# Softmax sums issued three steps behind their scores in a hybrid attention layer

### What is the reference?

```python
h = _rmsnorm(x, pre_norm[layer])
parts = jnp.split(h @ w_in[layer], split_at, axis=-1)
# A: dilated sliding-window attention, 3 groups of 8 heads of 64,
#    (window, dilation) = (128,1), (512,4), (2048,16)
for g, (window, dilation) in enumerate(DIL_CONFIGS):
    o, l = _dilated_attention(q, k, v, dilation, (window // 2) // dilation)
out_a = ...            # group outputs weighted by softmax over their log-sum-exps
# B: attention over an 8 x 16 neighbourhood in a 32 x 64 grid, 8 heads of 64, relative bias
out_b = _merge_heads(_neighbourhood_attention(..., na_rpb[layer]))
# C: cross-attention into 256 memory tokens, 4 heads of 128
out_c = _merge_heads(_cross_attention(...))
y = (gates[:, :, 0] * ((out_a * jax.nn.silu(g_a)) @ w_branch_a[layer])
     + gates[:, :, 1] * ((out_b * jax.nn.silu(g_b)) @ w_branch_b[layer])
     + gates[:, :, 2] * ((out_c * jax.nn.silu(g_c)) @ w_branch_c[layer]))
y = y @ w_out[layer]
x = x + _rmsnorm(y, post_norm[layer])
```

### Which lines change?

The sums of a step are issued one step later: where two steps were pending after a step's scores, three are now. The number of `pt` buffers stays four. The three steps still pending at the end of the attention are issued ahead of merges 2, 3 and 4, where two were issued ahead of merges 2 and 3.

```diff
@@ -655,7 +655,7 @@
         s_part, pv_part, nslots, n_pv = att_items(w)
         done = 0
         for n in range(nslots):
-            drain_pv(1)
+            drain_pv(2)
             mask = s_part(n)
             pend_pv.append(lambda n=n: pv_part(n))
             goal = (n + 1) * len(dense) // nslots
@@ -845,8 +845,8 @@
                 for b in range(3):
                     n = P.count("mg")
                     P.count("mb")
-                    if n in (2, 3):
-                        drain_pv(3 - n)
+                    if n in (2, 3, 4):
+                        drain_pv(4 - n)
                     if n == 8:
                         P.add("wbload")
                     if n == 16:
```

### What does the profiler show before the change?

The page is one execution under the profiler, slowest core; times in us unless marked ns, Lnnn a source line. Parts: engine busy times, 40 slices in busy tenths (PEclk is TensorE's granted clock), DMA queues, the critical chain, the costliest instruction groups (busy, mean ns, idle before and its releaser), DMA issues.

```text
span 1033.9 us, 17830 instructions; the slowest of 8 cores (1028.6 to 1033.9 us)
## 1 busy us (share of the span) xinstructions
PE 949.6 (92%) x6160; PEld 476.4 (46%) x6160; DVE 424.6 (41%) x635; ACT 486.6 (47%) x736; POOL 214.6 (21%) x190
## 2 busy tenths in 40 slices
PE   3588999999999999899999779899899999999997
PEld 2353566655566655434343323333344444444443
DVE  3443235555433554343433345464222222222377
ACT  4464664444565445465666446555122222222343
POOL 0200010100220001221021223233544343333200
PEclk9899999999999999999999989999999999999999
DMA  8995243516434244753235742426564045020195
GB/s 208 290 130 92 72 64 55 83 38 108 79 68 73 52 93 62 149 90 71 48 60 77 122 67 32 53 33 72 80 126 62 1 48 76 1 41 2 76 309 205
DMA packets 93655, 89.62 MB, mean 87 GB/s; under 512 B 16256, under 2 KB 79744, under 8 KB 92928
## 3 DMA queue, kind: packets, MB, share of 16 engines
q0 software_dynamic: 55200, 30.41, 23.4%
q1 hardware_dynamic: 38368, 58.07, 22.7%
HBM read 100.71 MB, written 8.55 MB: 106 GB/s over the span
## 4 chain that ended last, share of the span: by engine, by line
PE 72%; DMA 15%; DVE 3%; issue 3%; SPq 3%; ACT 3%; POOL 1%; DVEq 0%; ACTq 0%; POOLq 0%
PE psall L933 25%; PE psall L1026 14%; PE psall L911 8%; PE psall L1038 7%; PE psall L1052 5%; PE psall L960 4%; DMA ring<-w_in 3%; DMA cB<-arena 3%; DMA scr_f<-cB 3%; DMA arena<-scr_f 3%; PE psall L986 2%; PE psall L946 2%; PE psall L971 1%; DMA arena<-arena 1%; ACT pt L1126 1%
## 5 line engine op out<-in xcount | busy, mean ns | idle before, releaser
L933 PE MATMUL psall<-hT,ring 128*128 128x512 bf16 x1536 | 361.9, 384 | 10.7 <-DMA ring<-w_in 8.0
L933 PEld LDWEIGHTS psall<-hT,ring 128*128 128x128 bf16 x1536 | 141.7, 98 | 185.7 <-issue 34.7
L1126 ACT ACTIVATE pt<-psall 128x1024 bf16<-128x1024 f32 (+3 forms) x176 | 167.7, 953 | 40.9 <-PE psall L946 20.0
L1026 PE MATMUL psall<-hT,ring 128*128 128x512 bf16 x768 | 182.6, 381 | 0.0
L1155 ACT ACTIVATE arena<-psall,mb_sb 128x512 f32<-128x512 f32 x96 | 66.0, 687 | 185.1 <-PE psall L1026 185.1
L1276 DVE TENSOR_TENSOR arena<-psall,arena 128x512 f32<-128x512 f32 x96 | 66.1, 691 | 177.3 <-PE psall L1038 161.0
L1104 ACT ACTIVATE arena<-psall 128x512 bf16<-128x512 f32 x128 | 76.4, 597 | 114.3 <-PE psall L933 114.3
L911 PE MATMUL psall<-ring,hT 128*128 128x256 bf16 x1024 | 124.6, 277 | 0.0
L1026 PEld LDWEIGHTS psall<-hT,ring 128*128 128x128 bf16 x768 | 75.4, 98 | 91.7 <-issue 2.1
L911 PEld LDWEIGHTS psall<-ring,hT 128*128 128x128 bf16 x1024 | 105.3, 115 | 14.6 <-issue 4.6
L1311 POOL DMA_DIRECT2D ring<-w_in x44 | 39.3, 895 | 322.4 <-PE psall L933 205.5
(11 more groups left out here) (90 smaller groups left out, 856.0 us busy)
## 6 DMA issues: line engine op xcount, KB each, us to landing
ring<-w_in POOLq DMA_DIRECT2D x44, 512.0 KB, 7.5
out<-hT SPq DMA_DIRECT2D x16, 512.0 KB, 4.3
arena<-arena SPq DMA_DIRECT2D x96, 64.0 KB, 2.7
accn<-x SPq DMA_DIRECT2D x8, 512.0 KB, 10.8
accd<-x SPq DMA_DIRECT2D x8, 512.0 KB, 9.7
accd<-scr_a SPq DMA_DIRECT2D x8, 512.0 KB, 5.8
arena<-scr_f SPq DMA_DIRECT2D x32, 128.0 KB, 2.9
arena<-scr_f SPq DMA_DIRECT2D x16, 256.0 KB, 5.7
```

The lines of the kernel that those rows point to most:

```text
L933: m = e.matmul(o, lhsT=wv[:, c, col:col + 128], rhs=hT[:, c, j["tb"] * 512:(j["tb"] + 1) * 512], start=(c == 0), stop=(c == 7))
L1026: m = e.matmul(bank(b0), lhsT=wv[:, c, a["nc4"] % 2 * 128:a["nc4"] % 2 * 128 + 128], rhs=hT[:, c, sl], start=(c == 0), stop=(c == 7))
L1126: e.activation(out=ps[j["ip"]][:, :, lo:hi], in_=sv[:, :, lo:hi], func=AF.Exp, scale=sc_c if kind == "scoreC" else 0.125).then_inc(s_exp, 1)
```

### What were the times without the change?

| | |
|---|---|
| time, median of 3 runs | 1035.88 us (1034.95 to 1039.01) |
| the profiled execution's own time | 1034.91 us |
| its span, slowest core | 1033.9 us (cores 1028.6 to 1033.9) |
| TensorE matmul busy | 949.6 us (92%) |
| ScalarE busy | 486.6 us (47%) |
| VectorE busy | 424.6 us (41%) |
| GpSimd busy | 214.6 us (21%) |
| TensorE share of the chain that ended last | 72%; DMA 15% |

### What happened to the run time?

The kernel now needs 1.8% more time.

The changed kernel takes 1055.38 us (median of 4 runs, 1054.62 to 1056.80) against 1036.28 us before (median of 4): the ratio is 1.0182, with a 95% interval of 1.0158 to 1.0207. It is slower by about 19 us. The profiled execution took 1054.62 us, with 1039.2 to 1053.6 us on the eight cores (before 1028.6 to 1033.9).

The account below looks back on a forecast made before the run. The prediction took TensorE to bound the kernel, so that the change could only win or lose waits. Its terms, -3 - 6.6 - 4 + 6 + 2.6 = -5 us, gave 1031 us, between 1024 and 1038.

Parts of the forecast that it names:

- the dilated part gives next to nothing: Dilated part of the attention: issuing the sums one step later was expected to change the time by next to nothing.
- half had been forecast: Sums waiting for their mask or bias product, 6.4 us in all: a third step removes perhaps half, -3 us.
- the cross-attention sums' wait for emptied banks: Last head pair: a projection would stand between neighbourhood and cross-attention sums, removing four waits, -6.6 us.
- the 1.0 us estimated: Pairs 0 to 2, sums behind the `bias_piece` step: about 1.0 us wait in 12 blocks, partly replacing others, +6 us.
- The gain of 4 us forecast at that gate: Gate of branch A, later attention: the later `fprod` falls between two gate products instead of ahead of both, -4 us.
- some 7.6 us of gain had been forecast: Later attention: the terms -3, -6.6, -4 and +6 us taken together, without the end's +2.6 us.
- a loss of 2.6 us had been forecast: End, at the merges: the last `fin` starts one merge later, and a merge already waits for that chain, +2.6 us.
- The rival that the prediction named: Later attention: emptying wait in full in all 12 blocks (20 us), gate waits stay, about 1045 us; slower had chance 0.15.

### Why was the prediction wrong?

The prediction was 1031 us, between 1024 and 1038; the kernel takes 1055.38 us.

1. **The step that failed: "the dilated part gives next to nothing".** It cost 14 of the 19 us: the stretch from the first dilated score to the first neighbourhood score went from 344.2 to 358.5 us, and a kernel with three steps in the dilated part alone was slower by a ratio of 1.0180 (1.0098 to 1.0261), while one with three steps in the later attention alone lost 1.0042 (1.0011 to 1.0073). The prediction looked at the distance between a step's scores and its own sums, which did grow. In the dilated part it did not look at the distance between a block's last sums and the next block's first sums, which share two banks that must be emptied in between (in the later attention it did count that pair). Issuing all sums a step later moves both to steps with other neighbours.

2. **The main cause.** In the dilated part the emptying of the banks came late for the next block's sums: TensorE waited 15.8 us for it on VectorE (3.4 us before) and 5.5 us on ScalarE (none before), on core 3. Three orders made that. First, the emptying fell behind a rotary product (the rotation of queries or keys on VectorE) that waits for its transfer: four such waits make 13.4 of the 15.8 us, and in the worst case VectorE stood idle 6.03 us for the transfer and TensorE 5.90 us for VectorE. Before the change two emptyings on that core also stood behind one, with two projections as cover, and TensorE waited 2.0 and 0.5 us. Second, the block's end fell on steps with one projection where there had been two, so there was less work to cover it. Third, after a window of dilation 1 two sums are issued back to back, and now a block ended between them: four waits of 1.4 us for ScalarE. At the depth of three, with the rotary product alone moved a step later the stretch fell to 348.7 us; with the two projections alone moved, to 350.1 us; with all three orders put right at the same depth, to 335.9 us, and the whole kernel was level with the one before (ratio 0.9992, 0.9963 to 1.0020). The whole kernel is the safer figure: 3.5 to 9.5 us of waiting for the last dilated emptying fell just behind the end of that stretch.

3. **No single order is the cause.** At a depth of two neither the rotary product moved a step later (ratio 0.9966, 0.9929 to 1.0002) nor the moved projections (0.9978, 0.9958 to 0.9999) cost anything. The first theory, that the order on VectorE alone explains the loss, predicted a slower kernel in the first of these and was wrong. Most of the loss comes when the emptying is delayed and the cover is short together, so each of the two repairs alone brought back more than half of it (9.8 and 8.4 of 14.3 us, which overlap); the repair of all three shows that removing them is enough, but how much each of the last two edits adds to the first was not measured one by one.

4. **The later attention gave back what it gained.** On core 3 sums waiting for a bias product fell from 6.4 us to nothing (half had been forecast), the cross-attention sums' wait for emptied banks from 6.6 to 0.4 us (forecast), the scores' wait for an exponential from 13.6 to 4.0 us. But the sums behind the step without matmuls waited 17.8 us in eleven waits. Eight of these were 1.1 to 1.3 us, close to the 1.0 us estimated; one was 5.1 us, and its chain of waits leads through the gate on ScalarE and GpSimd back to a transfer of denominators of 11.43 us. The gain of 4 us forecast at that gate did not come: TensorE's longest wait behind it went from 6.3 us at a score to 5.1 us at these sums, and ScalarE's own waits there, 10.8 us before and 4.5 us after on core 3, grew on five of the eight cores. The stretch went from 273.3 to 277.4 us where some 7.6 us of gain had been forecast; with three steps there and at the merges alone the median core took 1.4 us more (1032.8 against 1031.4 us).

5. **The end.** The merge stretch went from 253.5 to 254.9 us (medians of the cores) where a loss of 2.6 us had been forecast. The cores differed by more before (250.0 to 256.4 us), so it is not shown that the end cost anything. On core 3 the 4.6 us wait of a merge for the last chain disappeared and two waits of 2.9 and 1.1 us came at the first matmuls of merges (L1026) instead.

6. The rival that the prediction named, the full emptying wait behind the step without matmuls, was of the right kind and in the wrong part: 17.8 us of such waits in the later attention were nearly balanced by the waits they replaced, while the dilated part had nothing comparable to give back (4.7 us of waits for an exponential).

The Trainium skill, "PSUM — Partial Sum Buffer", section "Engine vs sequencer instructions", says that the queues of ScalarE, VectorE and GpSimd are strictly first in, first out. The trace agrees: the emptying of sums that had ended at about 256.1 us started at 262.08 us only, behind the rotary product for which VectorE stood idle until 259.81 us.

### What carries over to other kernels?

When a stage is issued a step later, check every pair that shares a buffer, not only the producer and its consumer: here the last sums of one block and the first of the next, with the emptying between them on another engine. For each such pair read from the trace what will stand ahead of the emptying in that engine's fixed order (here a rotary product or a reciprocal that waits for a transfer, and a gate product that waits for GpSimd), and how much work lies between on the bottleneck engine, since an uneven split of that work makes one step of shift halve the cover. Whether a deeper pipeline then pays was not shown: with the orders put right the dilated stretch was 8 us shorter than before, but at a depth of two moving the projections alone had already made it 3.4 us shorter, and the whole kernel was only level.

### What did the runs show of the hardware?

A long wait on TensorE costs more than itself. After the wait of 5.90 us sixteen projection matmuls took 3.22 us where sixteen of the same kind had taken 1.92 us before it. The granted clock in stretches of 5 us there (core 3 after the change; columns: stretch, length, busy time and instructions of each engine, granted clock, share of the transfer engines, GB/s):

```profile
255.00:260.00 5.00, 3.23 (x34) 2.20 (x31) 0.19 (x1) 2.11 (x3) 0.00 (x0) 1.00 0.91 156
260.00:265.00 5.00, 0.87 (x8) 0.58 (x8) 4.41 (x7) 0.00 (x0) 0.00 (x0) 0.64 0.11 30
265.00:270.00 5.00, 5.00 (x29) 3.05 (x28) 0.62 (x1) 1.51 (x2) 0.71 (x1) 0.68 0.76 169
270.00:275.00 5.00, 4.73 (x39) 2.03 (x37) 3.30 (x3) 2.71 (x4) 2.46 (x3) 1.00 1.01 142
```

The clock fell from 1.00 (2.4 GHz) to a mix of the two levels (0.64 and 0.68) while TensorE stood idle, and was back at 1.00 from 270 us. The Trainium skill, "TensorE: Matmul & The Clock Gate", Part 1, says that an array left idle falls to half its clock, 1.2 GHz; the trace agrees for the long wait: from 262 to 264 us, with no matmul running, the granted clock was 0.50.

After a wait of 2.68 us the next matmuls still took 0.38 us for four, as before it, but then the clock fell too (0.66 in the stretch from 220 us), and thirty-two projection matmuls took 5.33 us that take 3.67 us at 1.00:

```profile
219.09 0.38 PE L960 MATMUL psall<-pt,arena 128*64 128x192 bf16 x4 [2.68 <-DVE accd L1243]
...
219.90 5.33 PE L911 MATMUL psall<-ring,hT 128*128 128x256 bf16 x32
```

The slower matmuls are a part of the loss that no wait row shows. On core 3 the span grew by 18.3 us and TensorE's busy time by 6.6 us (949.6 to 956.2) with the same 6160 matmuls. The projections right behind the waits of 5.90, 2.68 and 3.57 us took 1.3, 1.7 and 1.6 us more than the same projections at 1.00. On the other five cores with a record of every matmul the busy time grew by 0.3 to 4.4 us.
